# Expert stages of a decoder step: four buffers for the Gelu's output in place of two, and another order on ScalarE and VectorE

**Profiler page.** The page is one execution under the profiler, slowest core; times in us unless marked ns, Lnnn a source line. Parts: engine busy times, 40 slices in busy tenths (PEclk is TensorE's granted clock), DMA queues, the critical chain, the costliest instruction groups (busy, mean ns, idle before and its releaser), DMA issues.

```text
span 4743.2 us, 60298 instructions
## 1 busy us (share of the span) xinstructions
PE 4029.8 (85%) x19517; PEld 3144.1 (66%) x19517; DVE 3153.4 (66%) x6719; ACT 1374.4 (29%) x2253; POOL 1167.8 (25%) x1217
## 2 busy tenths in 40 slices
PE   8999678857999999999478778789569999999994
PEld 1454334457999999999346522344469999999994
DVE  0144557896888888888545512558977888888886
ACT  0120013366333333333112100123673333333331
POOL 0000011185333333333100000111662332333332
PEclk9998689989999999999779978899799999999997
DMA  9777775445888888887377666745458888888883
GB/s 317 248 264 247 238 240 194 164 178 215 293 287 284 293 287 284 293 286 259 142 248 230 193 185 193 236 157 175 177 218 268 284 293 287 284 293 286 283 288 118
DMA packets 494570, 1151.15 MB, mean 243 GB/s; under 512 B 45310, under 2 KB 268559, under 8 KB 491104
## 3 DMA queue, kind: packets, MB, share of 16 engines
q1 hardware_dynamic: 293330, 689.92, 43.0%
q0 software_dynamic: 95824, 350.11, 22.5%
q10 hardware_dynamic: 105296, 109.71, 6.7%
HBM read 952.47 MB, written 197.09 MB: 242 GB/s over the span
## 4 chain that ended last, share of the span: by engine, by line
PE 56%; DVE 16%; DMA 9%; ACT 7%; issue 6%; SPq 3%; POOL 2%; POOLq 1%; ACTq 0%; DVEq 0%
PE ps L1569 16%; PE ps L1550 12%; PE ps L1566 6%; PE ps L272 5%; DMA arena<-in_peer_uT 4%; PE ps L449 3%; ACT u_parts_d L1603 3%; DMA x<-in_peer_uT 2%; PE ps L251 2%; DVE v_parts_d L1707 2%; DVE u_parts_d L1703 2%; DVE arena L1741 2%; POOL arena L1417 1%; ACT arena L1468 1%; DVE x L1724 1%
## 5 line engine op out<-in xcount | busy, mean ns | idle before, releaser
L1550 PE MATMUL ps<-h_parts_d,u_parts_d 128*128 128x384 f32 x6144 | 1113.4, 337 | 113.8 <-DVE u_parts_d L1703 70.9
L1550 PEld LDWEIGHTS ps<-h_parts_d,u_parts_d 128*128 128x128 f32 x6144 | 1065.1, 188 | 153.2 <-ACT arena L1610 112.7
L1569 PE MATMUL ps<-a_parts_d,v_parts_d 128*128 128x384 f32 x4608 | 809.0, 334 | 0.0
L1569 PEld LDWEIGHTS ps<-a_parts_d,v_parts_d 128*128 128x128 f32 x4608 | 799.6, 188 | 0.0
L272 PE MATMUL ps<-ring,hT 128*128 128x512 f32 (+1 forms) x1344 | 599.1, 604 | 21.3 <-DMA ring<-in_gla_wo 11.4
L1605 ACT ACTIVATE v_parts_d<-ring 128x1024 fp32r<-128x1024 f32 x256 | 250.0, 1048 | 940.3 <-PE ps L1569 940.3
L272 PEld LDWEIGHTS ps<-ring,hT 128*128 128x128 f32 (+1 forms) x1344 | 240.6, 182 | 371.7 <-issue 365.5
L1703 DVE TENSOR_TENSOR u_parts_d<-ring,u_parts_d 128x1024 fp32r<-128x1024 f32 x256 | 313.5, 1225 | 197.9 <-ACT u_parts_d L1603 197.2
L1672 POOL DMA_INDIRECT arena<-in_peer_v,arena x256 | 243.1, 950 | 811.8 <-DVE ps L1741 803.1
L1672 POOL DMA_INDIRECT hT<-u_rows,arena x256 | 292.1, 1141 | 372.5 <-DVE hT L1724 328.6
L1741 DVE SCALAR_TENSOR_TENSOR ps<-arena,ps 128x1024 f32<-128x1024 f32 x256 | 329.2, 1286 | 16.2 <-DVE arena L1731 11.3
(11 more groups left out here) (279 smaller groups left out, 4541.6 us busy)
## 6 DMA issues: line engine op xcount, KB each, us to landing
ring<-in_peer_uT SPq DMA_DIRECT2D x256, 512.0 KB, 6.0
ring<-in_peer_v SPq DMA_DIRECT2D x256, 512.0 KB, 7.2
arena<-in_peer_uT SPq DMA_DIRECT2D x186, 512.0 KB, 5.5
u_rows<-arena SPq DMA_DIRECT2D x440, 128.0 KB, 4.1
ring<-in_ada_w SPq DMA_DIRECT2D x96, 512.0 KB, 4.7
gates_dense<-arena ACTq DMA_DIRECT2D x24, 2048.0 KB, 6.3
x<-gates_dense ACTq DMA_DIRECT2D x64, 768.0 KB, 8.0
u_rows<-arena SPq DMA_DIRECT2D x76, 512.0 KB, 6.3
```

Of the source, the lines that this page charges most:

```text
L1550: mm = e.matmul(ps[:, tt % 2, 0:ND], w[:, m], hR[:, v, k], start=(k == 0 and n == 0), stop=(k == KC - 1 and n == 2))
L1569: mm = e.matmul(ps[:, 4 + m % 2, 0:ND], w[:, rows], aR[:, v, tt], start=begins, stop=ends)
```

**Timings so far.**

| | us |
|---|---|
| time, median of 3 runs (lowest, highest) | 4756.76 (4755.29, 4759.72) |
| the profiled execution's own time | 4744.97 |
| its span | 4743.2 |
| TensorE matmuls busy (85%) | 4029.8 |
| VectorE busy (66%) | 3153.4 |
| ScalarE busy (29%) | 1374.4 |
| hidden products, line 1550, busy (x6144) | 1113.4 |
| TensorE idle just before them | 113.8 |
| of that, waiting for VectorE, line 1703 | 70.9 |
| output products, lines 1566 and 1569, busy | 279.8 + 809.0 |
| TensorE idle just before them | 9.2 + 0.0 |

**Reference program.**

```python
def block(args):
    xb, eb, gb = args
    act = jax.nn.gelu(jnp.einsum('nd,nhkd->nhk', xb, emb_u[eb]), approximate=False) * gb
    return jnp.einsum('nhk,nhkd->nd', act, emb_v[eb])
```

**Change tried.** The Gelu writes into four buffers, one for each block of a turn, in place of two; the two new ones lie behind the sums of the sample tokens, for which the scratch area grows from 10300 to 11100 columns. A Gelu waits for the remainder that was made of its own buffer one turn earlier, not for the one of two blocks earlier. On ScalarE the copy of block 2 and the small Gelu of the gathered rows come after the high part of u and the Gelu of block 3. On VectorE the multiplication of block 2 comes first, the accumulate of the fifth row after it, and the remainder of block 2 and the dot of the fifth row come after the next u part and the multiplication of block 3.

```diff
--- before.py
+++ after.py
@@ -216,7 +216,7 @@
         modT = sb("modT", 2 * 4 * KC * NSEQ)[:, :].rearrange("p (l w k s) -> p l w k s", l=2, w=4, s=NSEQ)
         lay, ncon = const_layout()
         con = sb("con", ncon)
-        arena_w, pick_exp_w = 34360, 10300
+        arena_w, pick_exp_w = 34360, 11100
 
         with ExitStack() as over:
             over.enter_context(nc.sbuf_tensor("scratch_head_d", [P, pick_exp_w], F32))
@@ -1487,8 +1487,8 @@
         def stage_experts(l, turner):
             A = Arena(arena_buf, pick_exp_w)
             Y = A(KC, ND)
-            gel = Y[:, 0:2]
             y_sample = A(D)
+            gel = [Y[:, 0], Y[:, 1], A(ND), A(ND)]
             gt = [x.rearrange("p t c -> p (t c)")[:, v * DBLK * P:(v + 1) * DBLK * P].rearrange("p (b n) -> p b n", n=P) for v in range(2)]
             assert 2 * DBLK * P <= 3 * D
             xrow = A(2, D)
@@ -1606,12 +1606,13 @@
 
                 def gelu(t, tt):
                     e.wait_ge(*h_ps(t * TPG + (tt + 1)))
-                    e.wait_ge(*a_done(t * TPG + (tt + 1)))
-                    e.activation(gel[:, tt % 2], ps[:, tt % 2, 0:ND], ACT.Gelu).then_inc(h_read.sem, 1)
+                    if not (isinstance(t, int) and t == 0):
+                        e.wait_ge(*a_done(t * TPG + (tt - 1)))
+                    e.activation(gel[tt], ps[:, tt % 2, 0:ND], ACT.Gelu).then_inc(h_read.sem, 1)
 
                 def a_hi(t, tt):
                     e.wait_ge(*g_mul(t * TPG + (tt + 1)))
-                    e.activation(aR[:, 0, tt], gel[:, tt % 2], ACT.Copy).then_inc(a_hi_done.sem, 1)
+                    e.activation(aR[:, 0, tt], gel[tt], ACT.Copy).then_inc(a_hi_done.sem, 1)
 
                 def gates(t, v):
                     src = d["G"][0:DBLK].rearrange("b p c -> p b c")[:, :, bass.ds(t * (TPG * 32), TPG * 32)]
@@ -1638,13 +1639,13 @@
                     a_hi(t, 0)
                     a_hi(t, 1)
                     gelu(t, 2)
-                    a_hi(t, 2)
-                    if not first:
-                        picked_gelu(t - 1)
                     if not last:
                         e.wait_ge(*h_ps(t * TPG + 4))
                         hi_part(t + 1, 1)
                     gelu(t, 3)
+                    a_hi(t, 2)
+                    if not first:
+                        picked_gelu(t - 1)
                     a_hi(t, 3)
                     if load:
                         gates(t + 2, v)
@@ -1708,12 +1709,12 @@
 
                 def multiply(t, tt, v):
                     e.wait_ge(*h_read(t * TPG + (tt + 3)))
-                    g = gel[:, tt % 2].rearrange("p (b n) -> p b n", n=32)
+                    g = gel[tt].rearrange("p (b n) -> p b n", n=32)
                     e.tensor_tensor(g, g, gt[v][:, :, tt * 32:(tt + 1) * 32], ALU.mult).then_inc(g_mul.sem, 1)
 
                 def a_lo(t, tt):
                     e.wait_ge(*a_hi_done(t * TPG + (tt + 1)))
-                    e.tensor_tensor(aR[:, 1, tt], gel[:, tt % 2], aR[:, 0, tt].bitcast(F32), ALU.subtract).then_inc(a_done.sem, 1)
+                    e.tensor_tensor(aR[:, 1, tt], gel[tt], aR[:, 0, tt].bitcast(F32), ALU.subtract).then_inc(a_done.sem, 1)
 
                 def dot(c, j):
 
@@ -1769,15 +1770,15 @@
                     v_part(t, TPG - 1)
                     a_lo(t, 0)
                     a_lo(t, 1)
-                    if rows:
-                        if not (isinstance(t, int) and t == 1):
-                            accumulate(t - 2, TPG)
-                        dot(t - 1, TPG)
                     multiply(t, 2, v)
-                    a_lo(t, 2)
+                    if rows and not (isinstance(t, int) and t == 1):
+                        accumulate(t - 2, TPG)
                     if not last:
                         u_part(t + 1, 1)
                     multiply(t, 3, v)
+                    a_lo(t, 2)
+                    if rows:
+                        dot(t - 1, TPG)
                     a_lo(t, 3)
 
                 e.sem_inc(y_read.sem, 2)
```

**Forecast.** TensorE, busy 475.96 of 500 us, was taken to bound the expert stages. Two waits, 1.73 us a turn over 62 boundaries, gave 4756.8 - 107 = 4650, with a little more 4647 us; range 4632 to 4690.

**Outcome.** Faster: a run takes 2.9% less time than it did.

| | us |
|---|---|
| before, median of 4 runs (lowest, highest) | 4757.79 (4755.29, 4759.72) |
| with the change, median of 4 runs (lowest, highest) | 4615.86 (4611.91, 4624.13) |
| ratio, 95% interval | 0.9705 (0.9693 to 0.9717) |
| forecast (range) | 4647 (4632 to 4690) |

The direction and the two waits were right, the price of a wait was not.

What follows compares the result with a forecast made beforehand.

Steps and rivals of the forecast that it cites:

- the two waits: TensorE's hidden products each turn: the first's 0.47 us for a Gelu and the second's 1.26 us for u's remainder both go.
- the price of a wait: Per expert-stage turn, removed waits return their idle: 0.47 + 1.26 = 1.73 us, times 62 boundaries, 107 us.
- What bounds the stage: Steady part of the expert stages: TensorE bounds, busy 475.96 of 500 us at a granted clock of 1.00.
- a little more: Hidden products following without a wait start closer than their printed durations, so some extra time may return; 4650 became 4647 us.
- The slack of the u part: Before the second hidden product: u's remainder ends near 4370.1, the first product runs to about 4371.3, slack 1.2 us.
- The way to the other side: VectorE and DMA fall behind; late dot and remainder hold the output product 2.03 us a turn: 4775 us; slower 0.03.

**Why the prediction was right in direction and too small.**

The main cause of the measured 141.9 us is that two stops of TensorE per turn are gone, each worth its printed idle time plus about 0.27 us that the profile does not print as idle. A turn fell from 35.53 to 33.28 us, 2.25 us; with 31 turn boundaries in each of two layers that is 139.5 us, and the two expert stages became 68.8 and 70.2 us shorter, 139.0 us.

**What bounds the stage: right.** The prediction said TensorE, busy 475.96 of 500 us. With the change it is busy 500.00 of 500 us at the same granted clock of 1.00, and a turn is 192 matmuls at 0.1733 us and nothing else.

**That both waits go: right.** The prediction said that the next turn's first hidden product would no longer wait 0.47 us for a Gelu, nor the second 1.26 us for the remainder of u. Neither wait is in the trace after.

**The price of a wait: the step that failed.** The sum took the printed idle times, 0.47 + 1.26 = 1.73 us per turn, as the whole price, 62 x 1.73 = 107 us, and allowed only "a little more", 3 us, for hidden products that start closer together than their durations. The term measured 2.25 us. The missing 0.52 us is worked out from the trace before: matmuls in an uninterrupted stream start 0.173 us apart but each prints 0.334 us, so the printed idle begins 0.16 us after the moment at which the next one could have started; and 24 matmuls behind a stop print 4.42 to 4.44 us in place of 4.32 (23 x 0.1733 + 0.334), about 0.11 us more, all of it in the first five (1.14 us printed in the trace before, in place of 4 x 0.1733 + 0.334 = 1.03). The turn of before adds up: 4373.02 - 4367.33 is 5.69 us for 24 matmuls that need 24 x 0.1733 = 4.16, that is 1.26 idle + 0.27. That the extra belongs to the stop and not to its cause was shown by putting stops into the changed kernel: when TensorE waited at the same two places for its own last product, two printed idle times of 0.25 + 0.23 us lengthened the turn by 1.04 us, from 33.28 to 34.32, and the kernel took 4676.8 us, where the changed kernel is reckoned at 4609 us on that chip; the expert stages of its trace are 64.6 us longer. 62 x 0.52 = 32 us is what the sum lacked: 107 + 32 = 139 us, and the two stages gave 139.0.

What makes the first matmuls behind a stop slower was not tested. A difference that the trace before does show is in the weight loads (PEld): in an uninterrupted stream the first load of a block starts 0.18 us before the first matmul, behind the stop both start at 4373.02.

```profile
4373.02 4.11 PEld L1550 LDWEIGHTS ps<-h_parts_d,u_parts_d 128*128 128x128 f32 x24 [1.57 <-ACT arena L1610]
4373.02 4.42 PE L1550 MATMUL ps<-h_parts_d,u_parts_d 128*128 128x384 f32 x24 [1.26 <-DVE u_parts_d L1703]
...
4377.11 4.17 PEld L1566 LDWEIGHTS ps<-a_parts_d,v_parts_d 128*128 128x128 f32 x24
4377.29 4.32 PE L1566 MATMUL ps<-a_parts_d,v_parts_d 128*128 128x384 f32 x24
```

The Trainium skill, page "TensorE: Matmul & The Clock Gate", section "Single matmul latency", gives (398 + N) / 2.4 ns for a single bf16 matmul, from which 384 columns would take 326 ns (an estimate, since the operands here are fp32r), and its section "Step-by-step: what each phase is for" says that in a stream the drain of one matmul overlaps the fill of the next. This trace agrees: 334 ns printed, 173 ns from start to start. A stop pays the difference, 0.16 us.

**The two parts of the change are not additive, which the prediction did not see.** It counted 0.47 us for the buffers and 1.26 us for the order, as if each paid for itself. With the four buffers alone the kernel took 4817.8 us against 4749.1 us for the kernel before on the same chip, 1.4% slower: the start of the second hidden product was set by VectorE's order of work, so the first wait moved into the second, which grew to 2.0 us while the turn stayed at 35.56 us; and behind this longer stop the granted clock fell from 1.00 to 0.50 in 44 of 58 turns, 24 matmuls took 6.0 us in place of 4.45, and 44 such turns cost about 68 us. With the new order alone, on two buffers, the kernel took 4663.8 us, a gain of 85 us: its turn of 34.04 us keeps one stop of 0.47 us. Only after the order has made the u part early are the buffers worth anything, 0.76 us per turn and 53.9 us over both expert stages.

**The slack of the u part: right in sign, too large.** The prediction saw 1.2 us between the end of the u part (the remainder of u on VectorE) and the second hidden product. In the trace after it ends at 4256.57 us and the product starts near 4257.41 (4244.93 + 72 x 0.1733), 0.84 us. The difference is the same error as in the price: the forecast started the first product at the printed end of the one before, 4366.86, and let it run its printed 4.44 us; it can start 0.16 us earlier, and the next 24 x 0.1733 = 4.16 us after it, at 4370.86, which leaves 0.76 us behind the u part's 4370.1.

In the trace after, the u part and the last remainder of the turn (start, duration, engine, line):

```profile
4255.35 1.22 DVE L1704 TENSOR_TENSOR u_parts_d<-ring,u_parts_d 128x1024 fp32r<-128x1024 f32 x1
...
4259.34 0.56 DVE L1717 TENSOR_TENSOR a_parts_d<-arena,a_parts_d 128x384 fp32r<-128x384 f32 x1 [0.69 <-ACT a_parts_d L1615]
```

Putting the dot of the fifth row alone back in front of it, 1.15 us of VectorE, brought back a stop of 0.27 us and a turn of 33.86 us; the kernel took 4642.2 us, 107 us less than the 4749.1 of before, where the whole change gives about 140 on that chip. So the move of the dot was needed, and was worth about 33 us (its trace has the expert stages 32.5 us longer).

**The way to the other side did not come.** The late dot and the last remainder did not hold the output product up: the last remainder ends at 4259.34 + 0.56 = 4259.90 us, the output product starts at 4261.56. That is 1.66 us to spare, where the forecast had 1.9. VectorE is 85.6% busy (428.17 of 500 us) and the DMA share 0.89 (the forecast had 85% and 0.91), and neither ends a wait of TensorE within the turns; only the last output product of each stage waits 4.1 us for VectorE, against 4.6 before.

**What to carry to other kernels.**

A stop in a stream of short matmuls costs more than the idle time that the profile prints: take the start-to-start time of the stretch and subtract the count of matmuls times their spacing in an undisturbed run. Several small waits on one engine are worth more than their sum of idle, and removing the earlier one alone can merely move it into the later one, or do harm if the clock falls behind the stop that results, as it did here behind stops of 2.0 us. Before splitting a change into parts, find which chain sets each start; here the order came first and the buffers only paid behind it.

**What the runs showed of the hardware.**

- With four buffers in the old order TensorE stopped for 2.0 us (1.91 to 2.01 us printed) in 58 turns, and 44 of these stops were followed by a stretch at a granted clock of 0.50, 1.2 GHz, although TensorE had been busy without a gap for 33.5 us or more before each. No stretch of that kind is in the steady windows of the kernel before, whose regular stops are 0.47 and 1.26 us and whose granted clock there is 1.00; nor did the clock fall behind its stop of 1.48 us at the start of a stage. Behind the 4.1 us stop before the last output product of a stage the changed kernel has it too: 24 matmuls in 6.0 us, at a mean of 0.71. The Trainium skill, page "TensorE: Matmul & The Clock Gate", section "HAM oscillation — how this bites in real kernels", warns of such oscillation for idle gaps longer than this one; here the measurement decides, and the clock fell behind the shorter gap in three turns of four. Why the other quarter was spared was not settled.
- Made to wait for the result of its own last matmul, TensorE prints an idle time of 0.23 to 0.25 us and loses 0.52 us of the turn: the price of a bare dependence on its own output, with no other engine in it.
- With TensorE busy without a gap and the memory moving 307 GB/s, matmuls kept exactly the spacing of before (72 matmuls in 12.64 us in both traces); the median load of gates took 13.5 us to land in place of 8.0, and nothing waited for it.
